# A decoder layer with 32 experts on one core: expert weights of pairs 1 to 14 in 4 MB units

### Which function is being tuned?

```python
def moe_block(hn, w_router, b_router, w_gate_up, b_gate_up, w_down, b_down):
    ...                                      # top 4 of 32 experts for each of 256 tokens
    def expert_block(args):
        xb, e = args
        gu = xb @ w_gate_up[e] + b_gate_up[e]          # 1024 -> 2048, float32
        glu = jnp.minimum(gu[:, ::2], SWIGLU_LIMIT)
        lin = jnp.clip(gu[:, 1::2], -SWIGLU_LIMIT, SWIGLU_LIMIT)
        act = glu * jax.nn.sigmoid(SWIGLU_ALPHA * glu) * (lin + 1.0)
        return act @ w_down[e] + b_down[e]             # 1024 -> 1024, float32
...
h = h + mixer_block(h, ...)                            # attention, retention, gates, w_out
h = h + moe_block(rms_norm(h, ffn_norm[i]), ...)
ple_gate = jax.nn.sigmoid(rms_norm(h, ple_norm[i]) @ w_ple_gate[i])
h = h + ple_gate * (p[i] @ w_ple_proj[i])
return rms_norm(h, final_norm)
```

### What does the change do?

Pairs 1 to 14 are "wide". A wide unit is 4 MB in a whole tile (two neighbouring places of the ring), with four rows of w_gate_up or eight of w_down per partition, 32 KB of consecutive bytes. A wide pair has two gate/up steps and one down step. The gather takes columns by fours, a second copy of the gain is laid out the same way, and the activation is transposed with a step of eight, each transpose group after all four activation pieces. Pair 0 and pair 15 stay as they were. One empty place follows the projection in the ring.

```diff
@@ -162,13 +162,35 @@
         RANK[_name] = _r + 1
 
 PROJ_PAIR = 12
+def wide(p):
+
+    return 0 < p < PAIRS - 1
+
+
+def rows_per(p):
+    return 2 * ROWS if wide(p) else ROWS
+
+
+def gu_steps(p):
+    return GU_STEPS // 2 if wide(p) else GU_STEPS
+
+
+def dn_steps(p):
+    return DN_STEPS // 2 if wide(p) else DN_STEPS
+
+
 STREAM = []
 for _p in range(PAIRS):
-    STREAM += [("gu", _p, _s, _h) for _s in range(GU_STEPS) for _h in range(2)]
+    _rest = [None] if wide(_p) else []
+    for _s in range(gu_steps(_p)):
+        for _h in range(2):
+            STREAM += [("gu", _p, _s, _h)] + _rest
     if _p == PROJ_PAIR:
-        STREAM.append(("proj", _p, 0, 0))
-    STREAM += [("dn", _p, _s, _h) for _s in range(DN_STEPS) for _h in range(2)]
-PLACE = {unit: u for u, unit in enumerate(STREAM)}
+        STREAM += [("proj", _p, 0, 0), None]
+    for _s in range(dn_steps(_p)):
+        for _h in range(2):
+            STREAM += [("dn", _p, _s, _h)] + _rest
+PLACE = {unit: u for u, unit in enumerate(STREAM) if unit}
 N_UNITS = len(STREAM)
 BANK_ORDER = (0, 2, 1, 3)
 PIECES = [(0, 0, 512), (0, 512, 1024), (1, 0, 512), (1, 512, 768), (1, 768, 1024)]
...
@@ -238,11 +260,14 @@
 
             return [s[:, 4096 * n:4096 * (n + 1)].rearrange("p (k n) -> p k n", k=KT) for n in range(2)]
 
-        job_gu = halves(slot[0]) + halves(slot[3])
+        job_gu = halves(slot[0]) + halves(slot[1])
         job_dn = halves(down_slot)
         ring = [t[:, 4096 * n:4096 * (n + 1)] for t in slot + [down_slot] for n in range(2)]
+        two_slots = [t[:, :] for t in slot + [down_slot]]
+
         def slot_of(kind, p, step=0, half=0):
-            return ring[PLACE[kind, p, step, half] % RING]
+            at = PLACE[kind, p, step, half] % RING
+            return two_slots[at // 2] if wide(p) and kind != "proj" else ring[at]
 
         h = h_t[:, :].rearrange("p (t n) -> p t n", t=TT)
         xnT = xnT_t[:, :].rearrange("p (k n) -> p k n", k=KT)
...
@@ -429,6 +458,8 @@
         dn_w = a["w_down"][0].rearrange("e (k p) n -> e p k n", p=P)
         dn_runs = a["w_down"][0].rearrange("e (q p j) n -> e p q (j n)", p=P, j=2 * ROWS)
         gu_runs = a["w_gate_up"][0].rearrange("e (m p j) n -> e p m (j n)", p=P, j=ROWS)
+        dn_wide = a["w_down"][0].rearrange("e (q p j) n -> e p q (j n)", p=P, j=4 * ROWS)
+        gu_wide = a["w_gate_up"][0].rearrange("e (m p j) n -> e p m (j n)", p=P, j=2 * ROWS)
 
         def rows(w):
             return w.rearrange("(k p) n -> p k n", p=P)
@@ -444,21 +475,23 @@
 
             for half in range(2):
                 u = PLACE[kind, p, step, half]
-                fills = [v for v in range(u % RING, u + 1, RING) if STREAM[v][0] != "proj"]
+                fills = [v for v in range(u % RING, u + 1, RING) if STREAM[v] and STREAM[v][0] != "proj"]
                 eng.wait_ge(ld_unit[u % RING], 16 * len(fills))
 
         def ring_used(eng, u):
 
+            if STREAM[u] is None:
+                return
             kind, p, step, _ = STREAM[u]
-            early = GU_STEPS + DN_STEPS - 2
+            ahead = sum(gu_steps(q) + dn_steps(q) - 2 for q in range(p))
             if kind == "proj":
                 eng.wait_ge(proj_done, 4)
-            elif kind == "gu" and step < GU_STEPS - 1:
-                eng.wait_ge(unit_used, early * p + step + 1)
+            elif kind == "gu" and step < gu_steps(p) - 1:
+                eng.wait_ge(unit_used, ahead + step + 1)
             elif kind == "gu":
                 eng.wait_ge(gu_done, GU * (p + 1))
-            elif step < DN_STEPS - 1:
-                eng.wait_ge(unit_used, early * p + GU_STEPS + step)
+            elif step < dn_steps(p) - 1:
+                eng.wait_ge(unit_used, ahead + gu_steps(p) + step)
             else:
                 eng.wait_ge(dn_done, DN * (p + 1))
 
@@ -497,6 +530,8 @@
             with nc.allow_non_contiguous_dma(reason="a gain by partition"):
                 sp.dma_start(gffn.rearrange("p (m j) -> p m j", j=ROWS),
                              a["ffn_norm"][0].rearrange("(m p j) -> p m j", p=P, j=ROWS)).then_inc(s_gffn, 16)
+                sp.dma_start(gffn_wide.rearrange("p (m j) -> p m j", j=2 * ROWS),
+                             a["ffn_norm"][0].rearrange("(m p j) -> p m j", p=P, j=2 * ROWS)).then_inc(s_gffn, 16)
                 sp.dma_start(gple.rearrange("p (c k) -> p c k", c=2), a["ple_norm"][0].rearrange("(c p k) -> p c k", p=P, c=2)).then_inc(ld_tail["gain_ple"], 16)
             unit_ready(sp, "k1")
             sp.dma_start(W[0], w_mg[:, :, 0:D]).then_inc(ld["gate0"], 16)
@@ -509,8 +544,11 @@
 
                 kind, p, step, half = STREAM[u]
                 e = 2 * p + half
-                rows_of = gu_runs[e][:, step] if kind == "gu" else dn_runs[e][:, step]
-                sp.dma_start(ring[u % RING], rows_of).then_inc(ld_unit[u % RING], 16)
+                if wide(p):
+                    rows_of = gu_wide[e][:, step] if kind == "gu" else dn_wide[e][:, step]
+                else:
+                    rows_of = gu_runs[e][:, step] if kind == "gu" else dn_runs[e][:, step]
+                sp.dma_start(slot_of(kind, p, step, half), rows_of).then_inc(ld_unit[u % RING], 16)
 
             def load_fine(u, s):
 
@@ -550,6 +588,8 @@
                 load_unit(u)
 
             for u in range(RING, N_UNITS):
+                if STREAM[u] is None:
+                    continue
                 kind, p, step, half = STREAM[u]
                 if p == PAIRS - 1 and (kind, step) in FINE:
                     if half == 0:
@@ -560,6 +600,8 @@
                                 load_fine(v, s)
                     continue
                 ring_used(sp, u - RING)
+                if wide(p):
+                    ring_used(sp, u + 1 - RING)
                 if kind == "proj":
                     load_projection()
                 else:
...
@@ -1087,7 +1129,7 @@
                 for n in range(2):
                     dve.wait_ge(gather_done, 2 * p + n + 1)
                     v.tensor_tensor(xg[:, 4 * n:4 * n + 4], bank[banks[n]][:, :].rearrange("p (k s) -> p k s", k=4),
-                                    gffn[:, 4 * n:4 * n + 4].unsqueeze(2).to_broadcast([P, 4, P]), ALU.mult).then_inc(xg_saved, 1)
+                                    gain_of(p)[:, 4 * n:4 * n + 4].unsqueeze(2).to_broadcast([P, 4, P]), ALU.mult).then_inc(xg_saved, 1)
 
             positions(0)
             first_hot(0, hot0_made)
@@ -1363,6 +1405,12 @@
                               start=(k == 0), stop=(k == KT - 1))
                 return last
 
+            def by_wide_rows(k):
+
+                m, j = k // (2 * ROWS), k % (2 * ROWS)
+                at = P * 2 * ROWS * m + j
+                return slice(at, at + P * 2 * ROWS - j, 2 * ROWS)
+
             def by_rows(k):
                 return slice(ROWS * P * (k // ROWS) + k % ROWS, ROWS * P * (k // ROWS + 1), ROWS)
 
@@ -1487,11 +1535,13 @@
 
             def gate_up_pair(p):
 
+                r, steps = rows_per(p), gu_steps(p)
+
                 def piece(n, m, j):
                     for half, c in enumerate(AB):
                         w = slot_of("gu", p, m, half)
-                        last = mm(bank[4 + n][c, :], xg[:, ROWS * m + j, c], w[:, 2 * FF * j + CHUNK * n:2 * FF * j + CHUNK * (n + 1)],
-                                  start=False, stop=(m == GU_STEPS - 1 and j == ROWS - 1), skip_group_check=True)
+                        last = mm(bank[4 + n][c, :], xg[:, r * m + j, c], w[:, 2 * FF * j + CHUNK * n:2 * FF * j + CHUNK * (n + 1)],
+                                  start=False, stop=(m == steps - 1 and j == r - 1), skip_group_check=True)
                     return last
 
                 if p:
@@ -1504,14 +1554,14 @@
                         pe.wait_ge(xg_saved, 2 * p + n + 1)
                     if p:
                         bias(bank[4 + n], n, AB)
-                for m in range(GU_STEPS):
+                for m in range(steps):
                     fine = ld_fine["gu", m] if p == PAIRS - 1 and ("gu", m) in FINE else None
                     if not fine:
                         ring_landed(pe, "gu", p, m)
                     if p == 0 and m == GU_STEPS // 2:
                         pe.wait_ge(xg_saved, 2)
-                    if m < GU_STEPS - 1:
-                        for j in range(ROWS):
+                    if m < steps - 1:
+                        for j in range(r):
                             if fine:
                                 pe.wait_ge(fine[j], 32)
                             for n in range(GU):
@@ -1522,15 +1572,16 @@
                 for n in range(GU):
                     if fine and n % 2 == 0:
                         pe.wait_ge(fine[n // 2], 32)
-                    for j in range(ROWS):
-                        last = piece(n, GU_STEPS - 1, j)
+                    for j in range(r):
+                        last = piece(n, steps - 1, j)
                     last.then_inc(gu_done, 1)
 
             def act_transposes(p, n):
 
```

(39 more changed lines are left out.)

### What did one profiled run look like?

One profiled execution on the slowest core, in us unless ns is written; L12 is line 12 of the kernel. 1 busy time (PEld: TensorE's weight loads), 2 busy tenths in 40 slices (PEclk: granted clock), 3 DMA queues, 4 the chain that ended last, 5 costly groups with the idle time before them and its releaser, 6 DMA issues.

```text
span 1199.5 us, 12300 instructions
## 1 busy us (share of the span) xinstructions
PE 1131.5 (94%) x5322; PEld 551.8 (46%) x5322; DVE 276.5 (23%) x736; ACT 107.2 (9%) x229; POOL 2.4 (0%) x9
## 2 busy tenths in 40 slices
PE   8999999999999999989898989898989789999987
PEld 6868887734343433424243424243434234434334
DVE  3114212332512121303030202121221111312224
ACT  1014410200000000000000000000000000000012
POOL 0000000000000000000000000000000000000000
PEclk9999999999999999999999989999999999999999
DMA  9833339379999999999999999999999999999960
GB/s 345 319 141 141 140 148 413 127 318 429 427 428 427 427 427 427 428 428 427 428 427 428 427 427 427 427 428 428 428 427 427 425 427 426 428 427 426 416 271 35
DMA packets 44983, 443.15 MB, mean 369 GB/s; under 512 B 5320, under 2 KB 9952, under 8 KB 19456
## 3 DMA queue, kind: packets, MB, share of 16 engines
q1 hardware_dynamic: 44592, 442.05, 88.1%
q10 hardware_dynamic: 304, 0.28, 0.1%
q0 software_dynamic: 32, 0.01, 0.0%
HBM read 441.28 MB, written 1.05 MB: 369 GB/s over the span
## 4 chain that ended last, share of the span: by engine, by line
PE 60%; DMA 34%; SPq 3%; issue 1%; ACT 1%; DVE 0%; DVEq 0%
DMA slot<-in_w_gate_up 22%; PE bank L1493 19%; PE bank L1225 12%; PE bank L1572 12%; DMA down_slot<-in_w_gate_up 6%; DMA slot<-in_w_down 5%; PE bank L1471 4%; SPq L526 3%; PE bank L1362 2%; PE bank L1684 2%; PE bank L1432 2%; PE bank L1233 1%; PE bank L1440 1%; DMA slot<-in_w_in 1%; ACT gates L614 1%
## 5 line engine op out<-in xcount | busy, mean ns | idle before, releaser
L1493 PE MATMUL bank<-slot,gates 128*64 128x512 f32 x1664 | 387.6, 606 | 30.0 <-DMA slot<-in_w_gate_up 28.9
L1493 PEld LDWEIGHTS bank<-slot,gates 128*64 128x64 f32 x1664 | 129.5, 139 | 275.3 <-issue 272.8
L1572 PE MATMUL bank<-slot,gates 128*64 128x512 f32 x800 | 192.3, 597 | 5.0 <-ACT gates L614 3.3
L1016 DVE TENSOR_SCALAR xnT<-bank 128x256 f32<-128x256 f32 x64 | 27.2, 425 | 386.6 <-PE bank L1493 385.9
L1572 PEld LDWEIGHTS bank<-slot,gates 128*64 128x64 f32 x800 | 64.1, 137 | 105.2 <-issue 104.0
L1493 PE MATMUL bank<-down_slot,gates 128*64 128x512 f32 x384 | 100.6, 604 | 8.7 <-DMA down_slot<-in_w_gate_up 8.7
L720 ACT ACTIVATE xnT<-xnT 128x256 f32<-128x256 f32 x64 | 26.7, 417 | 780.0 <-DVE xnT L1016 780.0
L1225 PE MATMUL bank<-xnT,slot 128*128 128x256 f32 x384 | 83.5, 379 | 0.0
L1225 PEld LDWEIGHTS bank<-xnT,slot 128*128 128x128 f32 x384 | 72.8, 190 | 10.3 <-issue 0.5
L1572 PE MATMUL bank<-down_slot,gates 128*64 128x512 f32 x224 | 63.7, 595 | 1.2 <-ACT gates L614 1.2
L1471 PE MATMUL bank<-branches,small 128*128 128x512 f32 x128 | 61.0, 620 | 2.7 <-issue 2.7
(11 more groups left out here) (219 smaller groups left out, 648.5 us busy)
## 6 DMA issues: line engine op xcount, KB each, us to landing
slot<-in_w_gate_up SPq DMA_DIRECT2D x101, 2048.0 KB, 35.4
slot<-in_w_down SPq DMA_DIRECT2D x47, 2048.0 KB, 33.5
down_slot<-in_w_gate_up SPq DMA_DIRECT2D x23, 2048.0 KB, 35.1
down_slot<-in_w_down SPq DMA_DIRECT2D x13, 2048.0 KB, 34.1
slot<-in_w_merge_gate SPq DMA_DIRECT2D x2, 4096.0 KB, 14.2
slot<-in_w_gate_up SPq DMA_DIRECT2D x6, 1024.0 KB, 33.0
slot<-in_w_down SPq DMA_DIRECT2D x6, 1024.0 KB, 22.4
slot<-in_w_in SPq DMA_DIRECT2D x2, 2048.0 KB, 15.7
```

The costliest lines, as they stand in the source:

```text
L1016: v.tensor_scalar(glu[b], psum[:, 0:CHUNK:2], LIMIT, None, ALU.min).then_inc(clip_sem, 1)
L1493: last = mm(bank[4 + n][c, :], xg[:, ROWS * m + j, c], w[:, 2 * FF * j + CHUNK * n:2 * FF * j + CHUNK * (n + 1)], start=False, stop=(m == ...
L1572: last = mm(bank[6 + n][c, :], actT[:, 4 * q + j, c], slot_of("dn", p, q, half)[:, D * j + CHUNK * n:D * j + CHUNK * (n + 1)], start=(q == ...
```

### How long did it take before?

| | before |
|---|---|
| median of 3 runs | 1199.44 us |
| the profiled execution's own time | 1201.29 us |
| its span | 1199.5 us, mean granted TensorE clock 0.984 |
| TensorE busy | 1131.5 us (94%) |
| DMA packets, bytes | 44983, 443.15 MB, mean 369 GB/s over the span |
| DMA rate in 25 of the 28 slices (30 us each) from 270 us to 1109 us | 427 to 429 GB/s; 425 and 426 in the others |
| chain that ended last | PE 60%, DMA 34%, SPq 3% |
| waits of L1493 (gate/up products) for transfers | 28.9 us (14 times) and 9.8 us (5 times) |

### What did the forecast say?

The prediction took transfers to bound the stage. From 1199.4 us it took off 4.5 us for faster arrival and added 5.8 us for the coarser end, giving 1200.7 us, with a range of 1195.5 to 1204.5.

### What happened to the run time?

Slower: a run takes 0.77% more time than it did.

The kernel after takes 1209.05 us (1208.72 to 1211.19, 4 runs) where before takes 1199.95 us on the same chip; the ratio is 1.0077 (95% interval 1.0064 to 1.009), 9 us slower. Its profiled execution took 1208.83 us, with a span of 1207.0 us and a granted clock of 0.994.

A forecast was written before the change was run, and what follows sets the result against it.

The forecast's parts named there:

- late end: End of the stream: the down step of pair 14 must wait for all 8 MB; 5.5 to 7 us lost, slow products included.
- The bound: Expert stage: transfers bound it; a pair takes 58.8 us of transfers against 52.8 us of TensorE.
- The ring stays fed: Ring of five tiles: three, 29 us of transfers, are loading while TensorE holds two for 14 us.
- The rate: Weight stream, 14 pairs: 48 runs fewer per engine and pair at 6 ns each save 4 us (2 to 7).
- slow products after one long idle time: Down step of pair 14: 64 products slow down after idle time in one piece, another 1 to 2.5 us late.
- The sum: Whole kernel: 1199.4 us less 4.5 us gained plus 5.8 us lost, or 1200.7 us.

### Why was the prediction wrong?

The forecast was 1200.7 us, no clear change. The kernel became 9 us slower, outside the range. The main cause of the measured outcome is two gaps in a stream of transfers that had none, 7.5 us from 305.5 to 313 us and 6.5 us from 992 to 998.5 us: with pairs 1 and 2 back in 2 MB units 7.7 us came back, with pairs 12 to 14 back in 2 MB units and 2 MB for the projection 9.5 us (about 3 us of them are the late end), and with both the kernel took 1192.0 us, ratio 0.9931 (0.9914 to 0.9948). About half of that last gain has another source, told in the sum below.

**The bound was right.** I held that transfers bound the stage. With each 4 MB tile loaded by two transfers of 2 MB in 16 KB runs, and the same releases, the kernel took 6 us more, so a faster or slower stream still passes into the time.

**"The ring stays fed" is the step that failed.** I said that three of the five tiles, 29 us of transfers, load while TensorE holds two for 14 us. That is so in the middle pairs, where TensorE waits for weights. It is not so where TensorE is behind and the ring is full of weights not yet used. After pair 0 every tile that came free was filled at once, and the next one came free only at the end of a 14 us step: the second down load of pair 1 went out at 313 us, when the stream had been dry since 305.5 us. In the kernel before all such loads were out by 305.3 us, with no gap. The margin was narrow: in the trace of before the last two of these loads went out from 304.5 to 305.3 us, and what had been ordered ahead of them would have lasted until about 307.8 us (an estimate, from the bytes that had arrived in after when its stream ran dry). Nor is it so at the projection, which holds a place until the end of pair 12: with the empty place after it, that is a whole tile of five for 1.25 MB of data. The next tile could be ordered only when the projection's last product was done, at 997.5 us, and the stream had been dry since 992 us. How much of this gap is the empty place and how much the coarse steps of pair 12 is open, as the run without it changed both.

**The gather was left out.** Taking one column in four, not one in two, raised the weight load of the gather from 196 to 329 ns (median) and the gather from 3.97 to 7.67 us. In most pairs this fell into time in which TensorE waited anyway; in the first gap it delayed the release by 3.7 us. With the gather alone put back, the kernel took 1205.4 us, some 5 us less than after.

The page "SBUF — State Buffer" of the Trainium skill, section "Specifications (TRN2)", states 16-byte lines that need at least two hits per line for full bandwidth. A step of four float32 values is 16 bytes, one hit per line, and a step of two is two hits; the gather's 329 ns against 196 ns agree with it. The weight loads recorded with the activation transposes do not show such a price (209 ns at a step of four, 189 ns at eight, medians), and why they differ from the gather is open.

**The rate was undersized.** I took 6 ns for a run and 4 us (2 to 7) in all. The steady windows went from 427.5 to 431 GB/s, so a pair's 25.17 MB take 58.4 us and not 58.9 us, 0.48 us for each of 14 pairs, 6.7 us. In one queue of 16 a 16 KB run takes 613.2 ns at the first rate and a 32 KB run 1216.4 ns at the second, 2 x 613.2 - 1216.4 = 10 ns saved for each run that goes, if all is put down to the runs. The 6 us that the 16 KB runs cost, over 48 runs in each of 14 pairs, give 9 ns. The section "Bandwidth" of the page "DMA: Bandwidth & Descriptors" of the Trainium skill gives about 10.5 ns for a packet, taken from a 4 KB transfer issued by GpSimd; the 9 to 10 ns of these traces are close to it. I had read the 3 to 9 ns from slices of 2.1 us in the last pair, which scatter between 401 and 455 GB/s.

**The late end was real and oversized.** I took 5.5 to 7 us for a down step that cannot run ahead of its last transfer. With pair 14 alone back in 2 MB units 2.6 us came back, and its half microsecond of faster rate was lost with them, so the end cost about 3 us. The forecast that TensorE would lose 1 to 2.5 us more in slow products after one long idle time did not come true, as the slower gather filled most of that idle time: 64 products took 13.9 us, and the granted clock rose from 0.984 to 0.994. With the gather alone put back the mean clock was 0.975, and 64 products after such a wait took 15.65 us, so the cost itself exists.

**The sum was put together loosely.** I wrote 4.5 us for the gain and 5.8 us for the loss, where the working gave 4 us and 5.4 to 6.9 us. With 4 and the middle, 6.2 us, it comes to 1201.6 us, which changes nothing in the verdict.

In sum, the two traces can be laid side by side by the moment at which the same bytes of the experts' stream have arrived. The stream of after begins 2.3 us sooner (SyncE's first issue at 227.4 against 229.7 us), since the first 32 products of the program took 7.20 us and not 9.44 us. No expert weight is used until then, so the expert steps have no part in it, and what made the difference is open. At 40 MB after is 5.6 us late: the first gap cost about 8 us. At 300 MB it is 1.3 us late: the faster rate won 4.3 us back. At 340 MB it is 9.3 us late: the second gap and the short dip ahead of it cost 8 us. The stream ends 8.9 us late, and the last down product 11.6 us late, so the late end cost about 3 us. Behind that product after takes 4.1 us less, because before stood idle there for 2.69 us and then ran at a clock that fell to 0.50. That leaves 7.5 us between the two spans, and 9 us between the medians.

The pause behind the last down product is in the trace of before and in none of the seven traces of changed kernels. It was seen in one execution of before; the prediction had no term for it, and its cause stays open. So the kernel with wide units in pairs 3 to 11 alone owes about 4 of its 8.4 us of shorter span to the missing pause and about 4 us to the wide units.

### What carries over to other kernels?

A coarser transfer changes two things at once, the rate and the release: check the order and release times of the loads at the places where the ring is full, at the start of the stream and around any buffer held for another purpose, and not in the steady middle alone. Where the stream is the bound, as here, use wide units only where its lead is more than one step, and keep a narrow tail, since the last steps cannot run ahead of their last byte. When a layout turns into a stride of an operand of TensorE, price the weight loads too.

### What did the runs show of the hardware?

Doubling the run of consecutive bytes per partition from 16 to 32 KB, and the transfer from 2 to 4 MB with it, raised the steady rate of 16 engines from 427.5 to 431 GB/s; put down to the runs alone, that is 9 to 10 ns for each run saved. A weight load of 128 float32 columns took 196 ns with a step of two values and 329 ns with a step of four in the same tile, while the activation transposes did not get longer when their step went from four to eight (weight loads 209 and 189 ns, products 284 and 273 ns, medians). In the kernel with the faster gather, 64 products behind a wait took 15.4 to 16.9 us, and 13.9 us otherwise: time taken from an engine that then waits longer can come back in part as slower work. And a chain that is 79% TensorE did not mean that TensorE was the bound: taking 3.7 us of it from each of 14 pairs gave 5 us of 52.
